# Attention outputs transposed by the DMA crossbar instead of TensorE, in a hybrid attention and Fourier layer

**Trace summary.** How to read it: one execution, slowest core, us unless ns; L and a number is a source line. 1 busy time by engine, 2 the same in 40 slices (tenths; PEclk the granted TensorE clock), 3 DMA queues, 4 the chain that set the end, 5 groups by cost and what they waited for, 6 DMA issues and landing times.

```text
span 1685.0 us, 26413 instructions; the slowest of 8 cores (1677.4 to 1685.0 us)
## 1 busy us (share of the span) xinstructions
PE 1575.0 (93%) x9286; PEld 787.4 (47%) x9286; DVE 680.4 (40%) x1063; ACT 604.6 (36%) x1116; POOL 433.8 (26%) x256
## 2 busy tenths in 40 slices
PE   0389989999999999999999999999999999999997
PEld 0145434445666666445444444444444444444443
DVE  0278465564232222466133333333333333333326
ACT  0164046567888788035311111111111111111134
POOL 1001144462100000040403422443143413341331
PEclk9999999999999999999999999999999999999999
DMA  9999998777946679736714663366336643564424
GB/s 158 187 276 224 166 161 156 138 115 121 165 87 106 121 148 130 200 51 86 115 31 70 101 92 50 60 101 97 53 53 99 100 64 51 87 101 72 78 62 165
DMA packets 92734, 189.39 MB, mean 112 GB/s; under 512 B 4160, under 2 KB 65344, under 8 KB 88896
## 3 DMA queue, kind: packets, MB, share of 16 engines
q0 software_dynamic: 78112, 142.65, 55.3%
q1 hardware_dynamic: 14496, 45.06, 8.1%
HBM read 321.95 MB, written 8.39 MB: 196 GB/s over the span
## 4 chain that ended last, share of the span: by engine, by line
PE 83%; DMA 10%; ACT 2%; DVE 2%; issue 2%; POOL 1%; SPq 0%; DVEq 0%; ACTq 0%; POOLq 0%
PE psum L703 26%; PE psum L684 25%; PE psum L660 7%; PE psum L449 6%; DMA arena<-w_ada 6%; PE psum L531 6%; PE psum L546 5%; PE psum L391 3%; DMA arena<-w_in 2%; PE psum L339 1%; DMA arena<-rope 1%; POOL arena L1314 1%; PE psum L357 1%; DMA arena<-w 1%; PE psum L581 1%
## 5 line engine op out<-in xcount | busy, mean ns | idle before, releaser
L1183 DVE TENSOR_TENSOR arena<-psum,arena 128x512 f32<-128x512 f32 x480 | 309.3, 686 | 550.5 <-PE psum L703 550.2
L703 PE MATMUL psum<-arena 128*128 128x512 bf16 x2048 | 451.5, 379 | 2.2 <-POOL arena L1314 2.2
L684 PE MATMUL psum<-arena 128*128 128x512 bf16 x2048 | 451.7, 379 | 0.0
L1314 POOL TENSOR_TENSOR arena<-arena 128x2048 bf16<-128x2048 bf16 x64 | 261.4, 4109 | 232.2 <-DMA arena<-w 232.2
L703 PEld LDWEIGHTS psum<-arena 128*128 128x128 bf16 x2048 | 200.2, 98 | 244.2 <-issue 3.8
L863 ACT ACTIVATE arena<-psum 128x512 f32<-128x512 f32 x128 | 75.3, 589 | 663.9 <-PE psum L684 663.8
L684 PEld LDWEIGHTS psum<-arena 128*128 128x128 bf16 x2048 | 200.2, 98 | 241.2
L822 ACT ACTIVATE arena<-psum 128x768 bf16<-128x768 f32 x288 | 227.2, 810 | 46.6 <-PE psum L531 36.8
L449 PE MATMUL psum<-arena 128*128 128x512 bf16 x672 | 153.5, 382 | 4.6 <-DVE arena L975 3.4
L531 PE MATMUL psum<-arena 128*128 128x384 bf16 x576 | 141.9, 328 | 6.4 <-ACT arena L782 3.7
L546 PE MATMUL psum<-arena 128*128 128x129 bf16 x1728 | 145.5, 221 | 0.3 <-ACT arena L822 0.3
(11 more groups left out here) (129 smaller groups left out, 995.1 us busy)
## 6 DMA issues: line engine op xcount, KB each, us to landing
arena<-w_ada POOLq DMA_DIRECT2D x48, 1024.0 KB, 14.0
arena<-w POOLq DMA_DIRECT2D x24, 2048.0 KB, 29.5
arena<-x_own SPq DMA_DIRECT2D x16, 1024.0 KB, 11.2
arena<-w_in POOLq DMA_DIRECT2D x6, 2048.0 KB, 20.3
arena<-w POOLq DMA_DIRECT2D x8, 1536.0 KB, 14.1
arena<-x_oth SPq DMA_DIRECT2D x8, 1024.0 KB, 9.6
arena<-w_out POOLq DMA_DIRECT2D x4, 2048.0 KB, 23.6
out<-arena SPq DMA_DIRECT2D x14, 512.0 KB, 2.6
```

The source lines that it names most:

```text
L684: ins = e.matmul(PS(a_item(b, j, tg) % 4), lhsT=WB[b % 2][:, kc, j * 128:(j + 1) * 128], rhs=h2T[:, kc, tg * 512:(tg + 1) * 512], start=kc ...
L703: ins = e.matmul(PS(b0 + ci), lhsT=A2T[b % 2][:, j, t * 128:(t + 1) * 128], rhs=W2C[b % 2][j][:, cb * 512:(cb + 1) * 512], start=n == 0, s ...
L1183: e.tensor_tensor(out=ACC[t][:, ca], in0=PS(b0 + ci), in1=ACC[t][:, ca], op=ALU.add).then_inc(d_bacc, 1)
L1314: e.tensor_tensor(out=W2C[b % 2][j], in0=W2C[b % 2][j], in1=GT2, op=ALU.mult).then_inc(g_w2, 1)
```

**Old kernel.**

| | before |
|---|---|
| time, median of 3 runs | 1688.94 us (1688.49 to 1689.68) |
| profiled execution, time | 1687.11 us |
| profiled execution, span of the slowest core | 1685.0 us |
| TensorE busy, whole span | 1575.0 us (93%) |
| ScalarE, VectorE, GpSimd busy | 604.6, 680.4, 433.8 us |
| first and last start of attention's exponential (288 times) | 397.8 and 670.8 us |
| first matmul of the output projection | 672.1 us |

**Task.**

```python
def gqa_scores_out(qblk, k_f, v_f):
    s = einsum('bqkgd,bnkd->bkgqn', qblk, k_f) * (HEAD_DIM ** -0.5)
    p = softmax(s, axis=-1)
    return einsum('bkgqn,bnkd->bqkgd', p, v_f)

attn = latent_attention(q, k, v, kc, vc)             # (B, S, 1536), 2304 keys per query
four = fourier_mix(u, w_f)                           # (B, S, 512)
x = x + gt1 * (concatenate([attn, four], axis=-1) @ w_out)
```

**Modification.** The plan no longer places the flips of units 0 to 30; only that of unit 31 stays on TensorE. SyncE waits for a unit's normalization and issues one transposing DMA from ON into mixT. VectorE waits, before it normalizes unit ui, for the DMA of unit ui - 2, and TensorE waits for all 31 at the start of the output projection. The Fourier pieces take every step from 36 on that has no piece of the modulation, and the fetch of the first output weights and of two tiles of x follows their end. The two loads of gate biases are issued behind the DMAs of units 2 and 10.

```diff
     for k in range(NSTEP):
         ui, pr = divmod(k, NPAIR)
...
-        if pr == 2 and ui > 0:
-            flips.append(ui - 1)
         if k >= 16 and (k - 15) * NADA // (NSTEP - 16) > (k - 16) * NADA // (NSTEP - 16):
             if ia < len(ada):
                 plan[k].append(('ada',) + ada[ia])
                 ia += 1
-        elif flips and not is_open:
-            plan[k].append(('flip', flips.pop(0)))
-            hold = 1
-        elif hold:
-            hold = 0
         elif not ended and k >= 36:
             if i4 == len(four):
                 plan[k].append(('fetch',))
...
                 f = four[i4]
                 plan[k].append(('four',) + f)
...
                     elif it[0] == 'four':
                         pe_fourier(e, it[1], it[2], it[3], it[4], t6)
-                    elif it[0] == 'flip' and it[1] < NUNIT - 1:
-                        pe_attention_flip(e, it[1], t6)
...
         def pe_output(e):
             e.wait_ge(d_b6, N6 - 1)
+            for i in range(2):
+                e.wait_ge(l_on[i], 16 * ((NUNIT - i) // 2))
...
                         e.wait_ge(p_pv, NPAIR * (ui + 1))
+                        if ui >= 2:
+                            e.wait_ge(l_on[ui % 2], 16 * (ui // 2))
                         e.reciprocal(out=stat[:, c:c + 3].unsqueeze(2), in_=o3[:, :, 128:129]).then_inc(d_on, 1)
...
         def sp_attention(e):
-            e.wait_ge(d_on, 2 * 3)
-            e.dma_start(out=GT1, in_=bgate_d[:, 0, :]).then_inc(l_gt[0], 16)
-            e.wait_ge(d_on, 2 * 11)
-            e.dma_start(out=GT2, in_=bgate_d[:, 1, :]).then_inc(l_gt[1], 16)
             for k in range(NSTEP):
                 for it, t6, t7 in PLAN[k]:
+                    if it[0] == 'norm' and it[1] < NUNIT - 1:
+                        ui = it[1]
+                        qt, kh = divmod(ui, NKV)
+                        e.wait_ge(d_on, 2 * ui + 2)
+                        e.dma_start(out=mixT[:, kh * GH:(kh + 1) * GH, qt * 128:(qt + 1) * 128], in_=ON[ui % 2], transpose=True).then_inc(l_on[ui % 2], 16)
+                        if ui in (2, 10):
+                            e.dma_start(out=(GT1, GT2)[ui // 10], in_=bgate_d[:, ui // 10, :]).then_inc(l_gt[ui // 10], 16)
```

More of the change, by code:

```diff
@@ L73, in attention_plan @@
     plan = [[] for _ in range(NSTEP)]
-    flips, hold, ia, i4, is_open, ended = [], 0, 0, 0, False, False
+    ia, i4, ended = 0, 0, False
     for k in range(NSTEP):
@@ L102, in attention_plan @@
                 plan[k].append(('four',) + f)
-                is_open = not ((f[0] == 'w' and f[2] == 3) or f[0] == 'x' or (f[0] == 's' and f[3] == 3) or (f[0] == 'o' and f[3] == 1))
                 i4 += 1
@@ L107, in attention_plan @@
     plan[-1].append(('flip', NUNIT - 1))
-    assert ended and ia == len(ada) and not flips
+    assert ended and ia == len(ada)
     t6, t7, out = 0, 0, []
@@ L285, in build_program @@
         l_w2 = [sem('l_w2s%d' % i) for i in range(2)]
+        l_on = [sem('l_on%d' % i) for i in range(2)]
         l_fg, s_out = sem('l_fg'), sem('s_out')
```

**Forecast.** ScalarE's exponentials bound attention, TensorE almost level, so TensorE work costs only by idling ScalarE. Saved waits of 9 us against 9 us given back, perhaps 1 us left, DMA hidden: 1688 us, 1682 to 1697.

**After the run.** Change in run time: +0.79%.

The changed kernel takes 1702.83 us (median of 4 runs, 1700.76 to 1703.78) against 1689.31 us for the kernel before: a ratio of 1.0079, with a 95% interval of 1.0064 to 1.0093. It is slower by 13.5 us. The profiled execution took 1703.78 us; its slowest core spans 1702.2 us.

What follows compares the result with a forecast made beforehand.

Steps and rivals of the forecast that it cites:

- The sum on TensorE: In attention: removing waits on flips and Fourier pieces gains 9 us, closed Fourier gaps give 9 us back; sum about zero.
- a flip without a wait: On TensorE in attention: a flip that waited for nothing, like that at 526.09 us, is nearly free; removing it gains nothing.
- the waits belong to PSUM bank 6: Waits belong to bank 6, not the flip; some 18 closed places between Fourier groups at 0.5 us give 9 us back.
- One reading: ScalarE in attention: nearly all of its 46.6 us of idle time is waiting for scores.
- the hiding of the DMA: Transposing DMA has about 17 us before VectorE needs its tile, some 8 us at the last; expected hidden, narrowly at the end.
- perhaps 1 us for all 31: The 31 streams of transposes taken from TensorE leave perhaps 1 us.
- The other side: Transposing DMA far slower than a rope load: VectorE, modulation weights and output projection wait, about 1700 us; slower given 0.30.

**Why the prediction was wrong.**

The prediction was 1688 us, 1682 to 1697; the kernel took 1702.83 us against 1689.31.

**The main cause.** The 31 transposing DMAs share the 16 DMA engines with the 1 MB loads of modulation weights that run through attention, and the two delay each other. It takes the transposing form: with plain copies of the same bytes instead, the kernel took 1691.31 us beside 1688.52 us for the kernel before on the same chip. With the modulation loads left out, and everything else as in the changed kernel, the transposes landed in 2.3 us, attention took 273.1 to 273.6 us on every core, and the time was 1690.87 us beside 1690.95 us for the kernel before. With the transposes left out instead it was 1690.45 us beside 1688.52. Each alone costs little; together they cost 13.5 us. Without the loads TensorE has no modulation weights to wait for, but before the change it did not wait for them either, so this alone does not flatter the comparison; the kernel before was not run without the loads.

**The sum on TensorE was right.** The prediction held that a flip without a wait is nearly free, since ScalarE sets the pace, and that the waits belong to PSUM bank 6 and come back when Fourier groups follow each other directly. Both stand: without modulation loads attention has no flips but one and takes 273.3 us, as the 273.0 us of before, and TensorE waits 7.3 us for bank-6 copies and the like where it waited 6.8 us. Moving work off TensorE gained nothing. One reading was too strong: of ScalarE's 46.6 us of idle time before, 36.8 us ended with scores, not nearly all; the sum does not hang on it.

**The step that failed was the hiding of the DMA.** The prediction gave a transpose some 17 us before VectorE needs its tile again, and sized it by 128 KB loads that landed in 6.2 us, so that it seemed hidden but for the end of attention, and it left perhaps 1 us for all 31. They cost some 12 us: with them the kernel was 13.5 us slower than before, without them 1.9 us. The transposes landed in 2.3 us beside nothing, in 19.2 us (median of four) beside queued modulation loads, and in up to 25.6 us on one core. The size was taken from one median, in a stretch that was not the one with the fullest queue: from 340 to 375 us, where those 128 KB loads ran, GpSimd's loads took 57% of the engines, and from 425 to 475 us the modulation loads had the engines 92% busy already before the change. And the end of attention was not where it broke: the last four transposes of the slowest core landed in 2.3 to 8.8 us, and the output projection did not wait.

**What a late landing does.** The tile's deadline sits on VectorE, which works in order. One transpose that landed 21.4 us after its issue made VectorE wait 10.53 us; the copy of a Fourier result stood behind that, TensorE waited 6.73 us for the copy, ScalarE idled 7.48 us, and TensorE ran behind the stop with a granted clock of 0.50 from 476.5 to 480 us, the lower of its two levels (1.2 of 2.4 GHz). Which cores are hit changes from execution to execution, and the slowest of eight counts, so the time shows the loss of an unlucky core. With four tiles instead of two this wait was gone on all cores and the time was 1695.48 us instead of 1702.83: about half of the loss.

**What the prediction left out.** The Fourier work ends earlier, so the fetch of 2 MB of output weights and two 1 MB tiles moves from 616.6 to 574.9 us, among the modulation loads; those then land in 25.7 us instead of 9.6 and TensorE waits up to 4 us for them. With the fetch alone put back to its old step the kernel took 1695.61 us, again about half of the loss; no core waited for these weights, and the cores without a stall took 273.0 to 274.5 us for attention. Yet the two halves do not add up: with four tiles and the late fetch together it took 1696.06 us beside 1690.95. There TensorE stops on single cores for 1 to 2.7 us with nothing in the profile that it waits for. Such stops came only in kernels with transposes beside modulation loads. Eight of the nine end 1.2 to 1.5 us after a late load on the queue that the profile marks as instructions, so TensorE may have waited for its instructions; no run settles it.

**The other side was named rightly and given too little.** The strongest way to a slower kernel in the prediction was a transpose that takes far longer than such a load, so that VectorE and the modulation weights wait, at about 1700 us. That is what happened, except that the output projection did not wait; it had only a part of the 30% given to slower.

**Crossbar or any DMA.** Plain copies of the same 96 KB in place of the transposes landed late too (up to 18.7 us), but left the modulation loads at 9.6 to 11.1 us (medians of the eight cores, 425 to 475 us), and the kernel took 1691.31 us. Page "Advanced Engine Details and Errata" of the Trainium skill, section "X-Bar Transpose (TRN2)", says that on trn2 "transpose DMAs are as fast as regular DMAs". Alone the trace agrees: 2.3 us at least for a transpose, 2.1 us for a copy. Beside queued loads it does not: transposes had a median of 19.2 us from 425 to 475 us on the slowest core, copies 9.4 us. Over the eight cores these medians are 9.1 to 20.1 and 6.1 to 9.4 us.

**What to carry to other kernels.**

Before work goes from a busy engine to DMA, look up the DMA share in the very stretch in which it will run and the landing times there, and give the tile enough buffers for the worst landing, not the median. Buffers alone are not enough where the DMAs also slow each other: four tiles instead of two brought back only half of the loss. See who holds the deadline: when it is an engine that works in order, everything behind it waits too. A plan that finishes some work earlier also moves the loads that hang on it; ask what they meet at their new place.

**What the runs showed that was not expected.**

- A crossbar transpose of 128 x 384 bf16 lands in 2.3 us alone; beside queued 1 MB loads its median was 9.1 to 20.1 us over the eight cores, 25.6 us at most. The loads' own medians went from 9.9 to 11.7 us before to 10.2 to 17.8 us; beside plain copies of the same size they were 9.6 to 11.1 us. Why the transposing form costs its neighbours more is open.
- SyncE was occupied for about 1.2 us by the issue of one transpose and 0.59 us by that of a plain copy.
- A stop of TensorE of a few us costs more than its length: behind it, two score matmuls took 0.85 us instead of 0.49. On a core with stops of 2.4 and 2.7 us attention took 281.6 us, 8.3 us more than on the quickest cores of that run.
- Single stops of TensorE may come from instructions that land late behind other DMAs; this is a pointer from the traces and not shown.
